# Two middle groups of the feed-forward outputs formed with seven products instead of eight, and all seven-product steps accumulating inside four PSUM banks

### What is the reference?

```
def rms_norm(x, g): y = x * rsqrt(mean(x * x) + EPS); return y * g
def swiglu(h, w_gate, w_up, w_down):
    return (silu(h @ w_gate) * (h @ w_up)) @ w_down
for layer in range(2):
    x = x + 0.5 * swiglu(rms_norm(x, g0), ...)      # feed-forward, D_MODEL 1024, D_FF 2816
    x = x + (attention and convolution in layer 0 | pooling mixer in layer 1)
    x = x + 0.5 * swiglu(rms_norm(x, g2), ...)      # feed-forward
return rms_norm(x, final_norm_g), caches
# 512 prompt tokens + 8 x 16 sample tokens = 640 columns, all float32
```

### What does the change do?

In groups 1 and 2 (the two middle groups of four) the output part also uses the seven-product scheme. A pair of output tiles by two token halves is one step of seven products of 3 x 3 matmuls, so a group's output part is 4 x 7 x 9 = 252 matmuls. The down-projection weights of these steps pass through the buffers and the weight sums of the gate-and-up steps. Each pair of hidden tiles needs three extra sums of hidden blocks, with high and low parts.

In all seven-product steps, of gate and up and of output, partial results now stay in PSUM: products 0, 2, 3 and 5 of a step add in place in bank 4 or 5 (by turns), product 1 in bank 6, products 4 and 6 in bank 7, and between two products of such a chain the intermediate value is copied out by ScalarE (gate and up) or added to x by VectorE (output). Products 3 and 5 of a step are issued inside the next step. The gate of the upper half and some hidden sums lie in PSUM banks 0 to 3. Group 3 keeps ordinary outputs and group 0 is ordinary throughout.

```diff
+PAIRS = KT // 2
+SEVEN = (1, 2)
 assert sum(GROUPS) == FT and max(GROUPS) == SLOTS
...
+STEPS = []
+for _g in range(1, len(GROUPS)):
+    _f = sum(GROUPS[:_g])
+    STEPS += [("in", _g, f) for f in range(_f, _f + GROUPS[_g])]
+    if _g in SEVEN:
+        STEPS += [("out", _g, q) for q in range(PAIRS)]
+N_STEPS = len(STEPS)
+CHAIN_BANK = {0: (4, 5), 2: (4, 5), 3: (4, 5), 5: (4, 5), 1: (6, 6), 4: (7, 7), 6: (7, 7)}
+def product_order():
+    order = []
+    for n in range(N_STEPS):
+        behind = n > 0 and not ends_group(n - 1)
+        high, low = ([(n - 1, 3)], [(n - 1, 5)]) if behind else ([], [])
+        if ends_group(n):
+            order += [(n, 0)] + high + [(n, 1)] + low + [(n, slot) for slot in (2, 4, 3, 6, 5)]
+        else:
+            order += [(n, 0)] + high + [(n, 4), (n, 1)] + low + [(n, 2), (n, 6)]
+    return order
...
-            def part(bank, slot, b):
-                hi, lo, _ = block_parts[b]
-                w_hi, w_lo = (weight_slots(w, slot, slot + 1)[:, 0].rearrange("p (k c) -> p k c", k=4) for w in (in_hi, in_lo))
-                for k in range(4):
-                    end = product(psum[:, bank, 0:HALF], w_hi[:, k], w_lo[:, k], hi[:, k], lo[:, k], k == 0, k == 3)
+            def chained(s, slot, wide, moving, before_k):
+                pe.wait_ge(fast_split, split_at(s, slot))
+                at = weight_slot(s, slot)
+                w_hi, w_lo = (weight_slots(w, at, at + 1)[:, 0, 0:wide * P].rearrange("p (k c) -> p k c", k=wide) for w in (in_hi, in_lo))
+                dst = psum[:, chain_bank(s, slot), 0:HALF]
+                for k in range(wide):
+                    before_k(k)
+                    v_hi, v_lo = moving(k)
+                    pe.matmul(dst, w_hi[:, k], v_hi, start=k == 0 and slot in (0, 1, 4), stop=False, skip_group_check=True)
+                    pe.matmul(dst, w_hi[:, k], v_lo, start=False, stop=False, skip_group_check=True)
+                    end = pe.matmul(dst, w_lo[:, k], v_hi, start=False, stop=k == wide - 1, skip_group_check=True)
                 end.then_inc(prod_mm, 1)
-            def fast_in(s, fresh, used):
-                for p, (b, bank) in enumerate(zip(PRODUCTS, PRODUCT_BANK)):
-                    if p in (0, 2, 4, 6):
-                        pe.wait_ge(fast_split, 4 * s + p // 2 + 1)
-                    if fresh is not None:
-                        pe.wait_ge(block_lo, 7 * fresh + BLOCKS.index(b) + 1)
-                    if p == 0:
-                        wait(pe, p1_done, s)
-                    elif s > 0:
-                        pe.wait_ge(evac_done, 7 * (s - 1) + (1, 2, 3, 5, 6, 7)[p - 1])
-                    if p >= 4:
-                        wait(pe, x_updated, used)
-                    part(bank, p, b)
+            def in_product(index, n, slot):
+                f = STEPS[n][2]
+                fast = chunk_of(index, f)
+                if slot in (0, 1, 4):
+                    bank_free(index, n, slot)
+                elif slot in (2, 6):
+                    pe.wait_ge(copy_done, copy_at(fast, {2: 0, 6: 4}[slot]))
+                elif slot == 3:
+                    pe.wait_ge(copy_done, copy_at(fast, 2))
+                else:
+                    pe.wait_ge(evac_done, read_at(fast, "high up"))
+                hi, lo, _ = block_parts[PRODUCTS[slot]]
+                if f == PLAIN:
+                    pe.wait_ge(block_lo, 7 * index + BLOCKS.index(PRODUCTS[slot]) + 1)
+                chained(N_STEPS * index + n, slot, 4, lambda k: (hi[:, k], lo[:, k]), lambda k: None)
+            def fold_product(index, n, slot):
+                _, g, q = STEPS[n]
+                if slot in (0, 1, 4):
+                    bank_free(index, n, slot)
+                else:
+                    pe.wait_ge(fold_done, fold_at(index, g, q, {2: 0, 3: 2, 5: 3, 6: 4}[slot]))
+                def hidden_ready(k):
+                    if q == 0 and slot in (2, 3, 5):
+                        pe.wait_ge(tsum_lo, sums_at(index, g, k, {2: 0, 3: 1, 5: 2}[slot]))
+                    elif q == 0:
+                        i, half = {0: (2 * k, 0), 4: (2 * k, 1), 1: (2 * k + 1, 0), 6: (2 * k + 1, 1)}[slot]
+                        pe.wait_ge(hidden_lo, hidden_at(index, g, i, half))
+                chained(N_STEPS * index + n, slot, 3, lambda k: hidden_block(slot, k), hidden_ready)
...
+            def copy(s, fast, slot):
+                act.wait_ge(prod_mm, product_at(s, slot))
+                if slot == 2:
+                    act.wait_ge(evac_done, read_at(fast, "low gate"))
+                elif fast:
+                    act.wait_ge(evac_done, read_at(fast - 1, {0: "high gate", 4: "high up"}[slot]))
+                act.activation(second_copy if slot == 4 else first_copy, psum[:, chain_bank(s, slot), 0:HALF], ACT.Copy).then_inc(copy_done, 1)
...
+            def in_step(index, g, i):
+                s, fast = step_of(index, g, i), chunk_of(index, sum(GROUPS[:g]) + i)
+                last = i == GROUPS[g] - 1
+                more = not last or g in SEVEN
+                behind, pair = i > 0, (i - 1) // 2
+                odd = g in SEVEN and behind and (i - 1) % 2
+                even = g in SEVEN and behind and (i - 1) % 2 == 0
+                if behind:
+                    gate_high(fast - 1)
+                copy(s, fast, 0)
+                if s % N_STEPS:
+                    fast_high(s, 3)
+                    fast_high(s, 4)
+                if behind and not even:
+                    upper_split(index, g, i - 1)
+                if not last:
+                    copy(s, fast, 4)
+                if odd:
+                    hidden_sum(index, g, pair, 0)
+                    hidden_sum(index, g, pair, 1)
+                if more:
+                    fast_high(s + 1, 1)
+                gate_low(fast)
+                if more and not last:
+                    fast_high(s + 1, 2)
+                if behind:
+                    lower_split(index, g, i - 1)
+                if last:
+                    copy(s, fast, 2)
+                    copy(s, fast, 4)
+                    if more:
+                        fast_high(s + 1, 2)
+                if even:
+                    upper_split(index, g, i - 1)
+                if odd:
+                    hidden_sum(index, g, pair, 2)
+                if not last:
+                    copy(s, fast, 2)
...
-            def evacuate(to, bank, more, s, p, number):
-                dve.wait_ge(prod_mm, 7 * s + p + 1)
-                dve.tensor_tensor(to, psum[:, bank, 0:HALF], more, ALU.add).then_inc(evac_done, 1)
-            def gate_low(s):
-                dve.wait_ge(p1_done, s + 1)
-                evacuate(t1[:, 0], 1, p1[:, :], s, 1, 1)
-            def gate_high(s):
-                dve.wait_ge(evac_done, 7 * s + 5)
-                evacuate(t1[:, 1], 5, u2[:, :], s, 6, 7)
-            def ups_begun(s, lows):
-                evacuate(u2[:, :], 2, p1[:, :], s, 2, 2)
-                for split in lows:
-                    fast_lo_split(*split)
-                dve.wait_ge(evac_done, 7 * s + 2)
-                evacuate(t2b[:, :], 3, u2[:, :], s, 3, 3)
...
+            def up_high(s, fast, g, i):
+                dve.wait_ge(prod_mm, product_at(s, 3))
+                dve.wait_ge(copy_done, copy_at(fast, 4))
+                dve.tensor_tensor(upper_of(g, i), psum[:, chain_bank(s, 3), 0:HALF], second_copy, ALU.add).then_inc(evac_done, 1)
+            def hidden_high(index, g, i):
+                fast = chunk_of(index, sum(GROUPS[:g]) + i)
+                even = g in SEVEN and i % 2 == 0
+                dve.wait_ge(gate_done, 2 * fast + 2)
+                dve.wait_ge(evac_done, read_at(fast, "high up"))
+                dve.tensor_tensor(upper_of(g, i), upper_of(g, i), high_gate, ALU.mult).then_inc(upper_done if even else hidden_done, 1)
...
+            def hidden_difference(index, g, i):
+                dve.wait_ge(upper_done, len(SEVEN) * 3 * index + 3 * SEVEN.index(g) + i // 2 + 1)
+                dve.wait_ge(hidden_lo, hidden_at(index, g, i, 0))
+                dve.tensor_tensor(psum[:, 2, 0:HALF], upper_of(g, i), psum[:, 1, 0:HALF], ALU.subtract).then_inc(hidden_done, 1)
+            def hidden_sum(index, g, pair, t):
+                dve.wait_ge(hidden_done, hidden_at(index, g, 2 * pair + 1, 0 if t == 2 else 1))
+                if t == 2:
+                    dve.wait_ge(tsum_lo, sums_at(index, g, pair, 0))
+                a, b = ((pair_odd[:, :], psum[:, 2, 0:HALF]), (pair_odd[:, :], pair_even[:, :]), (pair_low[:, :], psum[:, 2, 0:HALF]))[t]
+                dve.tensor_tensor(hidden_sum_source(t), a, b, ALU.subtract).then_inc(tsum_done, 1)
+            def hidden_sum_low(index, g, pair, t):
+                dve.wait_ge(tsum_hi, sums_at(index, g, pair, t))
+                dve.tensor_tensor(ht_lo[:, t, pair], hidden_sum_source(t), ht_hi[:, t, pair].bitcast(F32), ALU.subtract).then_inc(tsum_lo, 1)
...
+            def fold(index, g, q, slot):
```

(268 more changed lines are left out.)

265 lines of the change are left out of this document (142 added, 123 removed).

### What does the profiler show before the change?

How to read it: one execution, slowest core, us unless ns; L and a number is a source line. 1 busy time by engine, 2 the same in 40 slices (tenths; PEclk the granted TensorE clock), 3 DMA queues, 4 the chain that set the end, 5 groups by cost and what they waited for, 6 DMA issues and landing times.

```text
span 2027.1 us, 34383 instructions
## 1 busy us (share of the span) xinstructions
PE 2018.1 (100%) x13750; PEld 1999.4 (99%) x13750; DVE 1438.7 (71%) x2287; ACT 812.6 (40%) x1362; POOL 663.9 (33%) x723
## 2 busy tenths in 40 slices
PE   9999999999999999999999999999999999999998
PEld 8999999999999999999999999999999999999998
DVE  5786675864766678667587688485777878576685
ACT  6442333443434434333345354242335544333343
POOL 2562442502000056244240354262421356243340
PEclk9999999999999999999999999999999999999999
DMA  6233232333222223322233123223242213323222
GB/s 160 73 86 93 66 99 69 84 90 96 66 63 64 73 65 87 88 79 80 73 100 100 53 72 98 77 66 94 71 127 68 77 45 84 96 71 94 73 58 84
DMA packets 312846, 165.23 MB, mean 82 GB/s; under 512 B 15539, under 2 KB 310271, under 8 KB 312688
## 3 DMA queue, kind: packets, MB, share of 16 engines
q1 hardware_dynamic: 307840, 157.31, 28.3%
q0 software_dynamic: 2672, 4.65, 1.0%
q10 hardware_dynamic: 2176, 1.07, 0.2%
HBM read 159.01 MB, written 4.00 MB: 80 GB/s over the span
## 4 chain that ended last, share of the span: by engine, by line
PE 98%; DMA 0%; DVE 0%; ACT 0%; ACTq 0%; issue 0%; DVEq 0%
PE psum L544 32%; PE psum L546 32%; PE psum L545 32%; PE psum L927 1%; PE psum L822 0%; DMA in_raw<-in_ffn_w_up 0%; PE psum L589 0%; PE psum L786 0%; PE psum L606 0%; PE psum L806 0%; PE psum L829 0%; PE psum L828 0%; PE psum L795 0%; PE psum L569 0%; DVE x L1501 0%; PE psum L559 0%
## 5 line engine op out<-in xcount | busy, mean ns | idle before, releaser
L544 PE MATMUL psum<-xg_hi,in_hi 128*128 128x320 f32 x1952 | 608.3, 312 | 1.5 <-DVE xg_lo L1457 0.7
L546 PE MATMUL psum<-xg_hi,in_lo 128*128 128x320 f32 x1952 | 603.2, 309 | 0.0
L545 PE MATMUL psum<-xg_lo,in_hi 128*128 128x320 f32 x1952 | 603.1, 309 | 0.0
L1957 POOL TENSOR_TENSOR sums<-in_raw 128x256 f32<-128x256 f32 x288 | 269.1, 954 | 695.5 <-DVE in_lo L1423 463.9
L544 PE MATMUL psum<-f_hi,f_out_hi 128*128 128x320 f32 x1408 | 435.8, 310 | 0.0
L546 PE MATMUL psum<-f_hi,f_out_lo 128*128 128x320 f32 x1408 | 435.1, 309 | 0.0
L545 PE MATMUL psum<-f_lo,f_out_hi 128*128 128x320 f32 x1408 | 435.1, 309 | 0.0
L544 PEld LDWEIGHTS psum<-xg_hi,in_hi 128*128 128x128 f32 x1952 | 366.5, 188 | 5.7 <-issue 3.0
L545 PEld LDWEIGHTS psum<-xg_lo,in_hi 128*128 128x128 f32 x1952 | 366.6, 188 | 0.2
L546 PEld LDWEIGHTS psum<-xg_hi,in_lo 128*128 128x128 f32 x1952 | 366.5, 188 | 0.0
L544 PE MATMUL psum<-mix_hi,in_hi 128*128 128x320 f32 x864 | 267.0, 309 | 0.0
(11 more groups left out here) (236 smaller groups left out, 2769.2 us busy)
## 6 DMA issues: line engine op xcount, KB each, us to landing
in_raw<-in_ffn_w_gate SPq DMA_DIRECT2D x87, 512.0 KB, 4.0
in_raw<-in_ffn_w_up SPq DMA_DIRECT2D x86, 512.0 KB, 5.3
out_raw<-in_ffn_w_down SPq DMA_DIRECT2D x96, 384.0 KB, 3.4
out_raw<-in_ffn_w_down SPq DMA_DIRECT2D x32, 256.0 KB, 2.9
in_raw<-in_mix_w_in SPq DMA_DIRECT2D x14, 512.0 KB, 4.6
out<-y_nat SPq DMA_DIRECT2D x5, 512.0 KB, 3.4
in_raw<-in_mix_w_in SPq DMA_DIRECT2D x8, 256.0 KB, 4.4
out_raw<-in_mix_w_out SPq DMA_DIRECT2D x16, 128.0 KB, 2.9
```

The lines of the kernel that those rows point to most:

```text
L544: pe.matmul(dst, w_hi, v_hi, start=first, stop=False)
L545: pe.matmul(dst, w_hi, v_lo, start=False, stop=False)
L546: return pe.matmul(dst, w_lo, v_hi, start=False, stop=last)
L1957: last = pool.tensor_tensor(to[:, part], a[:, part], b[:, part], op)
```

### What were the times without the change?

| what | value |
|---|---|
| timed runs | 2027.02, 2028.01, 2029.37 us |
| profiled execution, span | 2027.1 us |
| PE busy | 2018.1 us (100%), 13750 matmuls recorded |
| VectorE (DVE) busy | 1438.7 us (71%) |
| ScalarE (ACT) busy | 812.6 us (40%) |
| GpSimd (POOL) busy | 663.9 us (33%) |
| granted TensorE clock | 1.000 over the span |
| chain that ended last | PE 98% |

### What was predicted before the run?

TensorE alone was taken to set the pace: 2028 - 41.5 for removed matmuls + 24 for late copies + 7 at group ends = 2017.5 us, lowered to 2011 us because contended means overstate waits; range 1992 to 2032.

### Faster or slower?

Run time went up by 0.81%.

The kernel after takes 2044.94 us (median of 4 runs, 2044.41 to 2045.30) against 2027.95 us: ratio 1.0081, 95% interval 1.0067 to 1.0095, 17 us slower. The forecast was 2011 us.

What follows compares the result with a forecast made beforehand.

Steps and rivals of the forecast that it cites:

- what is removed: TensorE's path in the feed-forward stages: 36 fewer matmuls in each of two groups of four stages, 288 x 0.144 = 41.5 us.
- the steps with three hidden sums: Every second gate-and-up step: copy of product 2 done near 15.4 us, wanted at 13.8; 16 waits of 1.5 us, 24 us.
- only two late steps in each group: Gate-and-up steps: TensorE waits some 1.5 us in 2 steps of each of 8 groups, those with three hidden sums.
- the group ends: Last hidden splits come just behind the first output products: about 0.9 us each, 8 x 0.9 = 7 us.
- the seven additions and the weight splits of an output step: Output step of 9.1 us: seven additions into x at 487 ns and weight splits of about 4 us fit.
- the discount at the end: Whole sum: contended means for every VectorE operation overstate the waits, so 2017.5 us was lowered to 2011 us as likeliest.
- a way to 2050 us: Strongest way to the other side: waits of 3 us in 16 steps and 2 us at each group end, 64 us back.

### Why was the prediction wrong?

**Main cause.** The change takes 288 matmuls from TensorE, 41.5 us, and gives back more in waits, because in-place accumulation makes the next product of a chain depend on a short copy or addition, and those stood last in the queues of their engines, which run in order. ScalarE's copy of product 2 was queued behind the split of a hidden sum or difference, which itself waited for VectorE: 42.0 us of waits in 32 steps. With that copy alone put ahead the kernel took 2013.67 us instead of 2044.94. VectorE's addition of product 2 into x was queued behind a weight split that waited for GpSimd and ScalarE: 12.8 us of waits. With that addition alone put ahead it took 2032.32 us. With both, 1999.52 us.

**Right: what is removed.** The prediction took TensorE's 144 ns per matmul and 36 fewer in each of 8 groups, 41.5 us. The profile after has 288 fewer, and the repaired kernel, 28.6 us faster than before with 10.5 us of named waits left, accounts for 39 of the 41.5 us.

**Right, size a little low: the steps with three hidden sums.** In every second gate-and-up step three sums of hidden blocks are formed. The prediction said that ScalarE's copy comes late there, behind the third sum, and put 1.5 us on each of 16 steps, 24 us. The records show 1.7 us: 26.7 us in 16 waits in a run where only these were left. The chain itself was well sized: from VectorE's first operation in such a step, at 131.52, to the end of the copy at 143.56 the trace has 12.0 us, and the prediction had 15.4 - 3.5 = 11.9 us. Within it sizes were off both ways: two splits and a sum of hidden blocks that lie in SBUF took 1.03, 1.03 and 0.93 us where the prediction had 0.5 to 0.65 us, and others took 0.48 us. Repairing these steps alone gave 18.0 us and not 27: 4.1 us of waits for the high gate and 1.4 us for a split hidden block came in their place, the waits in the steps between grew by 2.4 us, and about 1 us is not accounted for.

The long splits come beside GpSimd's work. The split of a hidden block of 128x320 took 484 ns on average when read from PSUM and 978 ns when read from `pair_low` in SBUF; an addition of the same size with both inputs in SBUF (L1763) took 0.48 or 0.49 us between 420 and 440 us, where GpSimd ran nothing. The Trainium skill, GPSIMD Engine Reference, Specifications, says that GpSimd shares its SBUF interfaces with VectorE and contends with VectorE instructions that have two SBUF inputs; the trace agrees, with 978 against 484 ns.

**Wrong: only two late steps in each group.** This is the step that failed, and the largest single miss. The prediction put no wait on the steps between, which form one hidden difference. They are late by 1.0 us each, 15.3 us in all, and not because VectorE is full. VectorE's weight split starts only when ScalarE has made the high part, and that waits for GpSimd's sum: at 150.02 GpSimd's 2.42 us, ScalarE idle 1.87 us, VectorE idle 1.39 us, then the difference, its split, the copy. GpSimd in turn had waited 5.24 us for VectorE to free the buffer of its sums. The prediction never put GpSimd into the chain. With the copy put ahead in these steps alone the kernel took 2031.53 us, 13.4 us less. That the steps with three sums before them cause this was a possible other reading; with only those repaired, the waits here stayed (17.7 us in 16), so it is not that.

**Wrong: where the output steps lose time.** The prediction put 7 us on the group ends, where the last hidden splits come just behind the first output products. The list of waits has none for them. It said the seven additions and the weight splits of an output step fit in 9.1 us. Their sum fits; their order does not: product 3 waits 0.2, 0.2 and 1.1 us for an addition queued behind a split that waits for GpSimd, 12.8 us in 24 waits. With the addition alone put ahead these waits were gone and the kernel was 12.6 us faster. The stage was judged by its busy time, though what counts is when each input of each operation comes.

**Wrong: the discount at the end.** The terms summed to 2017.5 us, and the prediction lowered that to 2011 us because contended mean durations would overstate the waits. The wide splits took about those means (1.36 and 1.39 us against 1.42 us), and the whole chain 12.0 us against 11.9 us, so there was nothing to take off.

From 2011 to 2044.94 us is 34 us. The steps with the difference are 15.3 us of it, the additions into x 12.8, the steps with the sums 2.7 (26.7 - 24), the discount 6.5 and the small waits for the low hidden half 1.8, less the 7 us at the group ends: 32.1 us. The list of waits does not show the other 2 us.

The prediction also named a way to 2050 us: waits of 3 us in the 16 steps with three sums and 2 us at each group end. That lies near the measured time by luck. The waits were not longer; there were twice as many late steps, and the output steps besides.

The Trainium skill, PSUM — Partial Sum Buffer, "Engine vs sequencer instructions", says that the queues of ScalarE, VectorE and GpSimd are strictly first in, first out. The trace agrees: ScalarE sat idle for 2.17 us while a copy whose input was ready stood behind a split that was not, and moving that copy was worth 31.3 us.

Still open: of the 13 us between 1999.5 and 1986.5 us, 10.5 us are waits that the trace names, for VectorE's low hidden half, its high gate and a split of a hidden block; whether another order or less work would remove them was not tried. Nor was accumulation in place run alone; that it costs nothing by itself is read from the last group, which accumulates in the same way but has ordinary outputs: TensorE is busy 20.00 of 20.00 us there in the window from 370 to 390 us.

### What carries over to other kernels?

When partial results accumulate in place, each read between two products becomes a deadline for TensorE: write down, for every such read, what stands before it in its engine's queue and which engine that waits for, through all hops (here GpSimd, ScalarE, VectorE, ScalarE). A busy share below 100% does not show that it fits: VectorE was busy 1438.7 us before and 1431.2 us after, and yet moving one 0.43 us copy in 32 steps was worth 31 us. Put operations that TensorE waits for ahead of those that wait for others.

### What did the runs show that was not expected?

- Separate late points in one pipeline added: 13.4 us and 18.0 us for the two halves of an edit, 31.3 us for the whole, 12.6 us more for the other edit, 45.4 us for all. TensorE had no slack in which to catch up, so each wait counted almost in full.
- A VectorE split of 128x320 took 484 ns on average with one input in PSUM, and 845 or 978 ns with both in SBUF in steps in which GpSimd works; the same operation in its 24 executions (from `pair_odd`) took between 481 and 1028 ns. So the place of a small temporary can be worth as much as leaving an operation out.
